# A two-layer diffusion backbone on one core: attention with transposed exponentials, late division and early queries, and a router whose first expert is fixed and loaded ahead of the choice

### Which function is being tuned?

```python
def attend(q, k, v):
    s = jnp.einsum('bqhd,bkhd->bhqk', q, k).astype(jnp.float32) * SOFTMAX_SCALE
    p = jax.nn.softmax(s, axis=-1).astype(v.dtype)
    return jnp.einsum('bhqk,bkhd->bqhd', p, v)

def moe_swiglu(h, w_router, w13, w2):
    logits = (h @ w_router).astype(jnp.float32)
    top_logit, top_expert = lax.top_k(logits, TOP_K)
    top_w = jax.nn.softmax(top_logit, axis=-1).astype(h.dtype)
    ...
    counts = jnp.bincount(expert, length=N_EXPERTS)
    padded = (counts + MOE_BLOCK - 1) // MOE_BLOCK * MOE_BLOCK
    ...
    def expert_block(args):
        xb, e = args
        a, g = jnp.split(xb @ w13[e], 2, axis=-1)
        return (jax.nn.silu(a) * g) @ w2[e]
```

### What was edited?

Attention (both layers):
- The queries of pair `j` are made three units ahead of the pair's first score; `qT` gets a second buffer at the place of `wsT`, so `wsT` and `bsp` are loaded behind all scores of the layer, at chunk `gv` 2.
- `turn` is a plain transpose with the identity and waits for the exponential alone; `diag` and its wait are gone.
- `values` has `pT` as the stationary operand and 64 columns of V moving, and its output has queries on partitions. ScalarE divides there, in the copy to `otok`. For each pair TensorE transposes `otok` back (`outputs`), ScalarE rounds the result to `oh` and VectorE splits it, once per pair.

Router:
- The first block is always expert 0's. Its first four chunks are loaded ahead of chunk `out` 1 of layer 1 when the last `gate` chunk is used, the next ones when the feature tiles are there. The places of `eraw`, `ehi` and `elo` in SBUF are laid out anew over the dense buffers.
- Logits go with the router weights stationary and 256 columns of `fT` moving, tile by tile, and come back through a copy and two small transposing matmuls.
- VectorE's chain is shorter; the first block's slots come straight from the ranks, ahead of the block list, which uses tables from a constant `rc` in place of a prefix sum. Rounding and remainders of the first chunks stand between these steps. The memsets go to GpSimd. The number of blocks is read later on TensorE, ScalarE and VectorE.

```diff
@@ plan
             accs += [("uq", L, j, h) for h in range(2)]
+
+            if j > L:
+                accs.append(("ot", L, j - 1 - L))
+        accs += [("ot", L, j) for j in range(3 - L, 4)]
...
+        def query_pair(L, s):
+            j, r = divmod(s + 3, pair_units(L))
...
+            return j if r == 0 and 1 <= j < 4 else None
+        def output_pair(L, s):
+            j, r = divmod(s - 3, pair_units(L))
+            return j - 1 if r == 0 and 1 <= j <= 4 else None
...
@@ SyncE
+            def fetch_first(i):
+                fetch(A["moe"][0:1], stored(i + (EFIRST if i < EPRE else -EPRE)), i)
             for c in range(total):
+                if c == CHUNK[("out", 1, 1)]:
+                    sp.wait_ge(chunk_used, CHUNK[("gate", 1, 7, 2)] + 1)
+                    for i in range(4):
+                        fetch_first(i)
...
-                    if c == CHUNK[("q0", L)]:
-                        if L:
-                            sp.wait_ge(sp_done, 4 * L)
+                    if c == CHUNK[("gv", L, 2)]:
+                        sp.wait_ge(sc_ready, sum(len(UNITS[i]) for i in range(L + 1)))
                         sp.dma_start(wsT[:], A["wsT"][L]).then_inc(layer_landed, 16)
...
+            sp.wait_ge(ft_in, KD)
+            for i in range(4, EPRE + ERAW):
+                if i >= ERAW:
+                    sp.wait_ge(e_lo, i - ERAW + 1)
+                fetch_first(i)
             sp.wait_ge(niter_ready, 1)
             n_iter = sp.value_load(niter_i[0:1, 0:1], min_val=BLOCKS_MIN, max_val=BLOCKS_MAX)
-            first = sp.value_load(ids_i[0:1, 0:1], min_val=0, max_val=EXPERTS - 1)
...
@@ TensorE, attention
                 def turn(u):
-                    pe.wait_ge(p_ready, base_u + u + 1)
+                    pe.wait_ge(exp_ready, base_u + u + 1)
...
-                        mm = pe.matmul(TB[:, i * P:(i + 1) * P], pr[:, u % 2, i * P:(i + 1) * P], diag[:, u % 2, :],
-                                       start=True, stop=True, skip_group_check=True)
+                        mm = pe.transpose(TB[:, i * P:(i + 1) * P], pr[:, u % 2, i * P:(i + 1) * P], ident[:])
...
-                        mm = pe.matmul(o_bank[u % 2][64 * h:64 * h + 64, 0:P],
+                        mm = pe.matmul(o_bank[u % 2][:, 0:VH], pT[:, u % 2, i * P:(i + 1) * P],
                                        V[:, lo // P + i, (2 * j + h) * VH:(2 * j + h + 1) * VH],
-                                       pT[:, u % 2, i * P:(i + 1) * P], start=(i == 0), stop=(i == nk - 1))
+                                       start=(i == 0), stop=(i == nk - 1))
...
+                def outputs(j):
+                    pe.wait_ge(o_ready, base_u + (j + 1) * pair_units(L))
+                    b = bank(("ot", L, j))
+                    for t in range(nq // P):
+                        mm = pe.transpose(b[:, t * P:(t + 1) * P], otok[:, t, :], ident[:])
+                    mm.then_inc(ot_psum, 1)
...
+                    if output_pair(L, s) is not None:
+                        outputs(output_pair(L, s))
+                    if 3 <= s <= len(units) + 2:
                         values(s - 3)
+                    if s and query_pair(L, s) is not None:
+                        queries(query_pair(L, s))
...
@@ TensorE, router
+            for k in range(KD):
+                pe.wait_ge(ft_in, k + 1)
+                mm = pe.matmul(MISC[0:8, 0:LAT], rw[:, k, :], fT[:, k, :], start=(k == 0), stop=(k == KD - 1),
+                               skip_group_check=True)
...
+                    if (t, half) == (0, 0):
+                        pe.wait_ge(lgt_ready, 1)
+                        for u in range(2):
+                            mm = pe.matmul(MISC[:, LAT + 8 * u:LAT + 8 * u + 8], lgT[:, u * P:(u + 1) * P],
+                                           ident[0:8, 0:8], start=True, stop=True, skip_group_check=True)
...
@@ ScalarE
-                        nc.scalar.activation(diag[:, u % 2, :], ident[:], ACT.Copy,
-                                             scale=rinv[:, u % 2:u % 2 + 1]).then_inc(p_ready, 1)
...
+                        nc.scalar.activation(otok[:, t, 64 * h:64 * h + 64], o_bank[u % 2][:, 0:VH], ACT.Copy,
+                                             scale=rinv[:, u % 4:u % 4 + 1]).then_inc(o_ready, 1)
...
@@ VectorE, router
+            rest_e(0, 0)
+            dve.wait_ge(lg_psum, 1)
...
+            chain(dve.scalar_tensor_tensor(rr[:], STAT[:, 0:16].rearrange("p (t e) -> p t e", t=2), 1.0, mask[:],
+                                           ALU.add, ALU.mult))
+
+            slots_of(rr, slice(0, 1))
+            rest_e(0, 1)
+            rest_gathered(0)
+            rest_e(0, 2)
```

More of the change, by code:

```diff
@@ L311, in build @@
         rr = place("rr", [P, 2, 8], F32)
[L312 to L317, removed]
+        rr16 = place("rr16", [P, 2, 2, 8], F32)
+        wt8 = place("wt8", [P, 2, 8], F32)
+        wt16 = place("wt16", [P, 2, 2, 8], F32)
+        valid = place("valid", [P, 2, 8], F32)
+        bsel = place("bsel", [P, 16], F32)
+        before = place("before", [P, 17], F32)
+        assert at[0] <= r0 + 2 * 4 * HN, (at[0], r0)
         at[0] = r0
@@ L700, in _, with queries @@
                 units = UNITS[L]
+                def queries(j):
+                    wh, wl = weights(("uq", L, j))
+                    for hh_ in range(2):
+                        b = bank(("uq", L, j, hh_))
+                        for k in range(3):
+                            cols = slice((k * 2 + hh_) * P, (k * 2 + hh_ + 1) * P)
+                            mm = mm3(b[:, 0:nq], wh[:, cols], wl[:, cols], cnh[:, 2 + k, 0:nq],
+                                     cnl[:, 2 + k, 0:nq], k == 0, k == 2)
+                        mm.then_inc(chunk_used if hh_ else part, 1)
                 def scores(u):
@@ L704, in scores @@
                     if (h, t) == (0, 0):
-                        wh, wl = weights(("uq", L, j))
-                        for hh_ in range(2):
-                            b = bank(("uq", L, j, hh_))
-                            for k in range(3):
-                                cols = slice((k * 2 + hh_) * P, (k * 2 + hh_ + 1) * P)
-                                mm = mm3(b[:, 0:nq], wh[:, cols], wl[:, cols], cnh[:, 2 + k, 0:nq],
-                                         cnl[:, 2 + k, 0:nq], k == 0, k == 2)
-                            mm.then_inc(chunk_used if hh_ else part, 1)
                         taken(pe, ("uv", L, 3))
+                        taken(pe, ("uq", L, j, 0))
                         taken(pe, ("uq", L, j, 1))
@@ L1060, in pre_squares, with round_e @@
                     nc.scalar.activation(t16[:, k, :], hres[:, k, :], ACT.Square).then_inc(sq_ready, 1)
+            def round_e(it, c):
+                act.wait_ge(raw_e[c % ERAW], (it * (EN // ERAW) + (c // ERAW + 1)) * 16)
+                if not (isinstance(it, int) and c < ESPLIT):
+                    act.wait_ge(e_used, it * EN + (c - ESPLIT + 1))
+                nc.scalar.copy(ehi[c % ESPLIT][:], eraw[c % ERAW][:]).then_inc(e_hi, 1)
             def copy_rows(v):
@@ L1320, in _ @@
             nc.scalar.activation(ew[:, 2:4], ew[:, 0:2], ACT.Exp).then_inc(e_exp, 1)
-            for c in range(ESPLIT):
+            for c in range(2, 4):
                 round_e(0, c)
@@ L1324, in _ @@
             copy_slots(1)
-            round_e(0, ESPLIT)
+            for c in range(4, ESPLIT + 1):
+                round_e(0, c)
             silu(0, 0, None)
@@ new lines, in per_token @@
+            def per_token(x):
+                return x.rearrange("p (o c) -> p o c", o=1).broadcast_to([P, 2, 8])
+            rest_e(0, 0)
+            dve.wait_ge(lg_psum, 1)
+            for t in range(2):
+                lg = MISC[:, LAT + 8 * t:LAT + 8 * t + 8]
+                chain(dve.max(top[:, t, :], lg))
+                chain(dve.max_index(topi[:, t, :], top[:, t, :], lg))
+            chain(dve.tensor_copy(topf[:], topi[:]))
+            chain(dve.tensor_tensor(oh1[:], per_token(idx8), topf[:, :, 0:1].broadcast_to([P, 2, 8]), ALU.is_equal))
@@ L1920 @@
         "ones": np.ones((P, P), np.float32),
-        "upper": np.triu(np.ones((P, P), np.float32), 1),
-        "iota": np.tile(np.arange(SLOTS, dtype=np.float32), (P, 1)),
+        "rc": np.concatenate([np.triu(np.ones((P, P), np.float32), 1)] + [np.tile(x.astype(np.float32), (P, 1)) for x in (
+            np.concatenate([np.tril(np.ones((16, 16)), -1).reshape(-1), np.ones(16)]), np.tile(np.arange(8), 2),
+            np.concatenate([[-1], np.zeros(7), np.full(8, SLOTS)]), np.repeat([0, SLOTS], 8),
+            np.arange(BLOCKS) - 100, np.arange(8))], axis=1),
+        "iota": np.tile(np.arange(1, SLOTS + 1, dtype=np.float32), (P, 1)),
         "sel8": np.stack([np.arange(P) == 32 * (i // 2) + i % 2 for i in range(8)], axis=1).astype(np.float32),
```

325 lines of the change are left out of this document (163 added, 162 removed).

### What does the profiler show before the change?

How to read it: one execution, slowest core, us unless ns; L and a number is a source line. 1 busy time by engine, 2 the same in 40 slices (tenths; PEclk the granted TensorE clock), 3 DMA queues, 4 the chain that set the end, 5 groups by cost and what they waited for, 6 DMA issues and landing times.

```text
span 2635.1 us, 32564 instructions
## 1 busy us (share of the span) xinstructions
PE 2461.8 (93%) x12206; PEld 1980.5 (75%) x12206; DVE 1775.2 (67%) x1876; ACT 1396.1 (53%) x1495; POOL 42.5 (2%) x84
## 2 busy tenths in 40 slices
PE   6989999998999997878798599999999999999997
PEld 3756768884787885657697588888888888888886
DVE  3556863435333334667664788888989898989886
ACT  3354453334222222454554576777777777777775
POOL 0001000001000000000000000000000000000000
PEclk8988989999999998988898799999999999999998
DMA  7234223344434334211362798989999999999894
GB/s 270 78 120 136 80 64 104 112 162 167 143 110 130 117 94 145 80 64 47 96 202 75 287 371 341 377 341 356 361 353 354 354 370 343 371 356 362 340 374 183
DMA packets 104683, 579.23 MB, mean 220 GB/s; under 512 B 11920, under 2 KB 13840, under 8 KB 54800
## 3 DMA queue, kind: packets, MB, share of 16 engines
q1 hardware_dynamic: 93072, 536.04, 55.4%
q0 software_dynamic: 11520, 41.95, 4.7%
HBM read 576.89 MB, written 1.05 MB: 219 GB/s over the span
## 4 chain that ended last, share of the span: by engine, by line
PE 86%; DVE 8%; ACT 3%; issue 1%; DMA 1%; SPq 0%; DVEq 0%; ACTq 0%
PE bank L560 24%; PE bank L561 24%; PE bank L562 24%; PE bank L719 2%; PE bank L741 2%; PE bank L623 2%; PE bank L729 2%; DVE cacc L1453 1%; PE bank L913 1%; DVE rstd L1394 1%; PE bank L975 1%; PE bank L598 1%; DVE t L1409 1%; DVE al L1415 1%; DVE wlo L1374 1%
## 5 line engine op out<-in xcount | busy, mean ns | idle before, releaser
L1738 DVE TENSOR_TENSOR elo<-eraw,ehi 128x2048 fp32r<-128x2048 f32 x388 | 885.1, 2289 | 144.8 <-ACT ehi L1299 143.7
L1299 ACT CAST ehi<-eraw 128x2048 fp32r<-128x2048 f32 x388 | 742.4, 1916 | 263.1 <-PE bank L562 257.3
L1374 DVE TENSOR_TENSOR wlo<-raw,whi 128x1024 fp32r<-128x1024 f32 x220 | 269.5, 1225 | 298.6 <-ACT whi L1023 296.9
L560 PE MATMUL bank<-ah,whi 128*128 128x512 f32 (+1 forms) x1088 | 401.1, 369 | 23.4 <-DVE al L1415 15.6
L560 PE MATMUL bank<-ehi,xgh 128*128 128x512 f32 x1024 | 406.2, 397 | 17.9 <-DVE xgl L1744 17.9
L561 PE MATMUL bank<-elo,xgh 128*128 128x512 f32 x1024 | 400.1, 391 | 0.0
L562 PE MATMUL bank<-ehi,xgl 128*128 128x512 f32 x1024 | 399.6, 390 | 0.0
L561 PE MATMUL bank<-al,whi 128*128 128x512 f32 (+1 forms) x1088 | 392.1, 360 | 0.0
L562 PE MATMUL bank<-ah,wlo 128*128 128x512 f32 (+1 forms) x1088 | 391.9, 360 | 0.0
L1023 ACT CAST whi<-raw 128x1024 fp32r<-128x1024 f32 x220 | 229.6, 1044 | 119.1 <-PE bank L562 119.0
L560 PEld LDWEIGHTS bank<-ah,whi 128*128 128x128 f32 x1088 | 209.2, 192 | 70.6 <-DVE al L1415 17.5
(11 more groups left out here) (266 smaller groups left out, 2865.2 us busy)
## 6 DMA issues: line engine op xcount, KB each, us to landing
eraw<-in_moe SPq DMA_DIRECT2D x388, 1024.0 KB, 4.8
raw<-in_dense SPq DMA_DIRECT2D x220, 512.0 KB, 3.6
mod_b<-in_mod POOLq DMA_DIRECT2D x48, 512.0 KB, 4.9
mod_a<-in_mod POOLq DMA_DIRECT2D x32, 512.0 KB, 3.9
mod_s<-in_mod SPq DMA_DIRECT2D x16, 512.0 KB, 12.9
hres<-in_xT SPq DMA_DIRECT2D x1, 2048.0 KB, 8.3
wsT<-in_wsT SPq DMA_DIRECT2D x2, 512.0 KB, 8.5
out_h<-hres SPq DMA_DIRECT2D x2, 512.0 KB, 2.9
```

Source lines behind the costliest of these rows:

```text
L560: pe.matmul(dst, wh, xh, start=first, stop=False, skip_group_check=True)
L1299: nc.scalar.copy(ehi[c % ESPLIT][:], eraw[c % ERAW][:]).then_inc(e_hi, 1)
L1374: dve.tensor_tensor(wlo[c % SPLIT][:], raw[c % RAW][:], whi[c % SPLIT][:].bitcast(F32), ALU.subtract).then_inc(w_lo, 1)
L1738: dve.tensor_tensor(elo[c % ESPLIT][:], eraw[c % ERAW][:], ehi[c % ESPLIT][:].bitcast(F32), ALU.subtract).then_inc(e_lo, 1)
```

### How long did it take before?

| | |
|---|---|
| median of 3 runs | 2633.77 us (2630.39 to 2642.51) |
| the profiled execution | 2636.96 us, its span 2635.1 us |
| mean granted TensorE clock | 0.958 |
| TensorE busy | 2461.8 us (93%) |
| VectorE busy | 1775.2 us (67%) |
| ScalarE busy | 1396.1 us (53%) |
| GpSimd busy | 42.5 us (2%) |

### What was predicted before the run?

TensorE bounds the expert loop, which stays unchanged, so gains lie ahead of it: 28 + 14 + 20 - 11 = 51 us off 2636.96 gives 2586, or 2583 as median (3.2 lower); range 2566 to 2607.

### Faster or slower?

The edit saved 2.5% of the run time.

The changed kernel takes 2567.4 us in the median of 4 runs (2565.24 to 2570.79) against 2634.16 us before: a ratio of 0.9747, 95% interval 0.9727 to 0.9767. That is 66.8 us less, 2.5%. 2583 had been forecast, with 2566 to 2607 as the range, so the time lies at the range's lower end: the gain was 67 us where 51 had been added up.

What follows compares the result with a forecast made beforehand.

Steps and rivals of the forecast that it cites:

- Early queries: Attention, layer 0: queries made three units ahead remove three waits (10 us) and the low-clock stretches behind them (12 us taken).
- Transposes: Attention units: four transposes take 0.45 us in place of 0.98; 0.5 less on a 512-key unit, 0.27 on a 256-key one.
- two queues so close don't run without loss: I take 28: Attention, layer 0: summed gain of 32 us cut to 28 (bounds 14 and 33), as VectorE alone needs 94 of 100.
- the value products: Attention units: exponentials stationary and 64 columns moving take 0.87 us in place of 1.02; bounds 0.15 gained or nothing.
- In layer 1: Attention, layer 1: VectorE becomes the bound, stage 61 us in place of 75.64, gain 14 (bounds 7 and 18).
- The stop in the dense end: Layer 1's second output chunk: TensorE stops 9 us behind early expert loads, restart 2 more; loss 11 (bounds 0 and 14).
- The router: Router: first expert matmul at 1459 in place of 1486.3, first turn held by VectorE; gain 20 us (bounds 11 and 24).
- The clock stays low: Rival, both attentions: TensorE's clock stays low with shorter matmuls, 68 + 20 us slower than now, 2713 in all; chance 0.06.
- VectorE binds both: Rival, both attentions: VectorE is the bound and half of their gain, 21 us, is lost: 2604; chance 0.17.
- The early loads hold nothing back: Rival, dense end: the output chunk slips past the early expert loads, 11 us more gained, 2572; chance 0.12.
- VectorE's order in the router eats the gain: Rival, router: remainders come later than placed, gain 11 us, 2592; chance 0.15.
- Queries not early in effect: Rival, attention: queries still end behind the score that wants them, waits and low clock stay, 27 us remain: 2607; chance 0.05.

### Why was the prediction right, and where it was off?

**Early queries** hold as forecast: 22 us had been put down in layer 0 (10 for waits, 12 for the clock), and taking them away again costs 21.4. One reading was too general: the clock does not fall after each wait. Behind the first wait of layer 0 it stayed at 1.00 for 27.84 us in the very trace that was read; the three low stretches that went into the sum are there. **Transposes** hold in layer 0: 0.54 us off four of them, 10.6 us for the stage, where the unit's terms had 12.

**The step that failed in layer 0** is the last one, "two queues so close don't run without loss: I take 28". TensorE and VectorE ran side by side with no loss, 94.92 us busy of 95.46; the plain sum on TensorE, 32 us, was nearer. The rest I put down to the value products, which no run takes out alone: they save 0.18 us of a 512-key unit, and my mean of 0.42 us a unit had left them nearly out, since 0.5 and 0.27 for the transposes alone make 0.385.

**In layer 1** the mechanism fits the trace: VectorE's work becomes the larger sum (48.34 of 53.05, TensorE 46.62), and TensorE's stops stand behind VectorE's bursts. The run that took work off VectorE could not confirm it, and where the clock falls TensorE has the larger sum (54.50 against 48.59 in the execution of 61.5 us). The size was off. The sum had 50 of work, 7 of gaps and 4 for the ends; the profile has 4.7 for both together. But 53.0 is one outcome of several: in executions with the same code the stage took up to 61.5, which is a gain of 14. The forecast of 61 stands at that end.

**The stop in the dense end** was forecast at 9 us and 2 for the restart; it is 10.5 longer than before, and the way to the last feature tile behind it 2.4 longer. The cause, four 1 MB loads ahead of a 0.5 MB one, is shown by the two runs that move them. The place was named wrongly: not the second output product but the end of the first, because VectorE's order puts the remainder of the late chunk ahead of the last steps of the last merged tile.

**The router** gave 24.0 us up to the first turn and lost 2.2 behind it to the clock, 21.8 in all for 20 forecast. The first expert product comes 28.9 us sooner for 27 forecast. VectorE's work decides the first turn, as forecast; what took the most of it off the way to the first product was not separated.

**The rivals.** *The clock stays low* did not come true in layer 0: 1.00 from 166.0 on, with the new transposes in every unit. The Trainium skill's rule (TensorE: Matmul & The Clock Gate, Part 4) that transposes don't engage the full clock does not show in these 86 us, in which they stand among products. What had been set against that rule, the rise behind the router's 16 transposes, weighs little, since 6.96 us of products stand right ahead of them. In layer 1 further low stretches do come in some executions, behind stops and not in units that follow each other without one, and cost 3.5 to 8.5 us. *VectorE binds both* fits layer 1 alone, as far as the busy times show it. *The early loads hold nothing back* is refuted by the stop. *VectorE's order in the router eats the gain* did not come true: the gain up to the first turn is 24.0, and the 5.91 us of TensorE's waiting are near the 5 that the forecast itself had put down. *Queries not early in effect* is refuted by the two waits that are left.

**The sum** fell short by 16 us in the median: about 8 in each attention and 2 in the router, less 2.5 for the dense end. The start and the stretch between the layers show 4.8 us more in the two traces, which are within the spread of executions (first scores from 156.6 to 158.7 us with the loads moved, 158.2 and 160.0 without; the stretch between the layers from 861.2 to 867.1).

### What carries over to other kernels?

A wait of 3 us on TensorE cost twice its length here, because the clock fell behind it; look for such waits before shortening the units between them, since with the waits in place shorter units gave nothing in layer 1 of the one run that shows it, and 14.7 us in layer 0. A load that is sent early pushes back the loads behind it in the same queue: place it behind the last one that somebody waits for, not at the first moment at which its buffer is free. When two engines' sums in a stage come close, count both, and take nothing off for their running side by side unless a trace shows a loss. Before reading a difference of some us in a stage with stops, profile the same kernel again.

### What I had not expected of the hardware

The same instructions in attention of layer 1 took 53.0, 56.5 or 61.5 us in different executions, with a mean granted clock of 0.94, 0.85 and 0.81: a stop of TensorE of 1.3 to 2.3 us was followed by some 8 us or more at 0.50 in some and by 1.00 in others, and a wait of 3.2 us in layer 0 likewise. And late queries with short units ran at a mean clock of 0.69, the lowest of all attention stages here, and so took as long as the longer units of the kernel before.
